# A decoder step on eight cores: the first weight tile in two transfers, the K weights loaded and split ahead of the Q units, and both layer norms computed relative to the mean of their first four tiles

## What was changed

There are three edits, and the mathematics of the result is the same in all.

- **Start.** B 0's weights come in two transfers on ACT's queue: the first two k tiles (128 KB, semaphore `s_first`), then the other six. B 1's load is issued right behind them and not behind the first x cast. ACT casts the first part ahead of x 0, and the rest behind x 1. DVE follows. The four matmuls on zeros behind the dt step of k = 1 are gone.
- **K weights.** A list `LOADS` sets the order of the loads: K 0 comes ahead of Q 0. Its slot of the ring is therefore filled as the first of SP's waiting loads, and Q 4's load, which now uses it next, waits until K 0's low part is written. ACT casts K 0 behind `first_tap(2)` of the third convolution, DVE subtracts behind `conv(2, 18)`. K 1 is cast behind `keep_q(6)`.
- **Layer norms.** PE sums the first four tiles while the fifth to eighth units run. DVE subtracts their mean m4 from tiles 0 to 4, and prepares tiles 5 to 7 as `ALPHA * x - m4`, so that each needs one addition when its unit ends. ACT squares the tiles as they come, POOL adds up the squares of tiles 0 to 5. Behind the last unit PE sums `racc` (tiles 4 and 5), tiles 6 and 7, then three tiles of squares. DVE computes the rest mean d (tiles 0 to 3 sum to zero by now), d squared, and the variance as the mean square less d squared. Subtraction of d is done by DVE for tiles 0 and 1, by POOL for tiles 2 to 7 in three pairs. Scale and shift: DVE for tiles 2 and 5, ACT for the six others. The squares lie in the gates' buffer and no longer over `mix`.

The diff, cut to what the prediction speaks of:

```diff
+LOADS = ([n for n in range(U_Q)] + [U_K] + [n for n in range(U_Q, U_K)] + [n for n in range(U_K + 1, N_UNIT)])
+FIRST_W = 2
-CENTRE = ((0, 1), (1, 2), (2, 4), (4, 6), (6, 8))
+FIRST = 4
+ADDED = 12
+CENTRE = ((0, 2), (2, 4), (4, 5))
+BY_VECTOR = (2, 5)
...
-            for u in range(RING, N_UNIT):
+            for u in LOADS[RING:]:
                 load(u)
...
                     step_of_dt(k)
-                    if k < 2:
+                    if k == 0:
                         zeros(BRIDGE)
...
-                    if k == lag:
-                        pe.wait_ge(s_wl, n + 1)
+                    if n == 0 and k == lag:
+                        pe.wait_ge(s_wl, 1)
+                    if k == lag + (FIRST_W if n == 0 else 0):
+                        pe.wait_ge(s_wl, split_done(U_B + n))
...
+            def sums(l, o, n):
+
+                total, squares = PS[:, 6, 256:256 + W], PS[:, 7, 0:W]
+                if n == FIRST:
+                    pe.wait_ge(s_acc, ADDED * l + 3)
+                    if l:
+                        pe.wait_ge(s_rstd, 5)
+                    mm(PS[:, 6, 0:W], ones, racc, start=True, stop=True).then_inc(s_mean, 1)
+                if n == KT - 1:
+                    pe.wait_ge(s_acc, ADDED * l + 4)
+                    mm(total, ones, racc, start=True, stop=False)
+                    pe.wait_ge(*evacuated(o + n - 1))
+                    mm(total, ones, res[:, n - 1, :], start=False, stop=False)
                     pe.wait_ge(*evacuated(o + n))
+                    mm(total, ones, res[:, n, :], start=False, stop=True).then_inc(s_mean, 1)
+                    pe.wait_ge(s_acc, ADDED * l + 9)
+                    mm(squares, ones, sqs[:, 0, :], start=True, stop=False)
+                    pe.wait_ge(s_sqs, 6 * l + 6)
+                    for m in (n - 1, n):
+                        op = mm(squares, ones, sqs[:, m, :], start=False, stop=(m == n))
+                    op.then_inc(s_var, 1)
...
             act.dma_start(wdt, wdt_in).then_inc(s_w[0], 16)
-            load(U_B)
+            act.dma_start(first[:, 0:cut_at], w_in[U_B - 1, :, 0:cut_at]).then_inc(s_first, 16)
+            act.dma_start(first[:, cut_at:], w_in[U_B - 1, :, cut_at:]).then_inc(s_w[place[U_B]], 16)
+            load(U_B + 1)
...
             first_tap(2, 18)
+            split_w(U_K)
             conv_silu(2, bown[:, 2, :])
...
-                if n in (KT - 3, KT - 1):
-                    split_w(U_K + (n == KT - 1))
+                if n == KT - 2:
+                    split_w(U_K + 1)
...
+                for n in range(KT - 3, KT):
+                    act.wait_ge(*evacuated(o + n))
+                    fn(sqs[:, n, :], res[:, n, :], ACT.Square).then_inc(s_sqs, 1)
+                act.wait_ge(s_rstd, 5 * l + 4)
+                fn(nrm[:, 2, :], nrm[:, 2, :], ACT.Sqrt, bias=small[:, 0:1]).then_inc(s_std, 1)
+                for n in BY_SCALAR:
...
+            def residual(l, x, out, done):
+
+                for n in range(FIRST + 1):
+                    stt(res[:, n, :], x(n), ALPHA, out(n), ALU.mult, ALU.add).then_inc(done, 1)
+                dve.wait_ge(s_mean, 2 * l + 1)
+                ts(nrm[:, 0, :], PS[:, 6, 0:W], 1.0 / (128 * FIRST), None, ALU.mult).then_inc(s_rstd, 1)
...
+                for n in range(FIRST + 1, KT):
+                    stt(res[:, n, :], x(n), ALPHA, nrm[:, 0, :], ALU.mult, ALU.subtract).then_inc(s_ctr, 1)
+                for n in range(FIRST + 1, KT):
+                    dve.wait_ge(s_ctr, 7 * l + n - 1)
+                    tt(res[:, n, :], res[:, n, :], out(n), ALU.add).then_inc(done, 1)
...
                 for n in range(KT):
+                    if n in (2, 4, 6):
+                        dve.wait_ge(s_acc, ADDED * l + 9 + n // 2)
                     tt(res[:, n, :], res[:, n, :], nrm[:, 3, :], ALU.mult).then_inc(s_nd, 1)
...
+            def centre(l):
+
+                pool.wait_ge(s_rstd, 5 * l + 2)
+                for lo in (2, 4, 6):
+                    if lo == 6:
+                        pool.wait_ge(s_sqs, 6 * l + 6)
+                    tt(res[:, lo:lo + 2, :], res[:, lo:lo + 2, :], nrm[:, 0:1, :].to_broadcast([128, 2, W]),
+                       ALU.subtract).then_inc(s_acc, 1)
```

More of the change, by code:

```diff
@@ L100 @@
 OBANKS = 5
-CENTRE = ((0, 1), (1, 2), (2, 4), (4, 6), (6, 8))
+FIRST = 4
+ADDED = 12
+CENTRE = ((0, 2), (2, 4), (4, 5))
+BY_VECTOR = (2, 5)
+BY_SCALAR = tuple(n for n in range(KT) if n not in BY_VECTOR)
 C_ID, C_TRI, C_KEEP, C_FAR, C_ONE, C_LIVE, C_ROW = 0, 128, 256, 384, 512, 640, 650
@@ L288, in build @@
         block = ctx.enter_context(nc.Block())
-        place, loads, before = [], [], []
-        for u in range(N_UNIT):
+        place, loads, before = {}, {}, {}
+        for i, u in enumerate(LOADS):
             n = (u - U_GATE) % len(s_w)
             further = u >= U_GATE and n >= RING
-            at = n if further else (U_GATE + n if u >= U_GATE else u) % RING
-            earlier = [v for v in range(u) if place[v] == at]
-            place.append(at)
-            loads.append(len(earlier) + 1)
-            before.append(earlier[-1] if earlier else U_GATE - 1 if further else None)
+            at = n if further else (U_GATE + n if u >= U_GATE else i) % RING
+            earlier = [v for v in LOADS[:i] if place[v] == at]
+            place[u] = at
+            loads[u] = len(earlier) + 1
+            before[u] = earlier[-1] if earlier else U_GATE - 1 if further else None
         def tile_at(u):
@@ L307, in split_at, with split_done, set_user @@
             return (spare[:, 0], spare[:, 1]) if u == U_B + 2 else (wh[:, i % SETS], wl[:, i % SETS])
+        def split_done(u):
+            return SPLIT.index(u) + 2
+        def set_user(u):
+            i = SPLIT.index(u)
+            if u == U_B + 2 or i < SETS:
+                return None
+            return U_B if u == U_K else SPLIT[i - SETS]
         def loaded(u):
@@ L768, in _ @@
                 out_units(O_OUT + n, [U_OUT + n], mix, (lambda i: (s_mix, i + 1)) if n == 0 else None)
-            mean(0, O_OUT)
-            variance(0)
+                sums(0, O_OUT, n)
             for n in range(KT):
@@ L778, in _ @@
                           (lambda i: (s_hid, i + 1)) if n == 0 else None)
-            mean(1, O_DOWN)
-            variance(1)
+                sums(1, O_DOWN, n)
         @block.scalar
@@ L790, in split_w @@
                 act.wait_ge(*loaded(u))
-                if i >= SETS and u != U_B + 2:
-                    act.wait_ge(s_unit, SPLIT[i - SETS] + 1)
+                if set_user(u) is not None:
+                    act.wait_ge(s_unit, set_user(u) + 1)
                 nc.scalar.copy(split_at(u)[0], tile_at(u)).then_inc(s_wh, 1)
@@ L1392, in _ @@
                 tt(tmp[:, n % 2, :], bank(O_SSM + n, U_SSM + 2 * n + 2), gT[:, n, :], ALU.mult).then_inc(s_bev, 1)
[L1393 to L1399 removed]
+            def residual(l, x, out, done):
[3 more added lines that the diff above has]
+                ts(nrm[:, 0, :], PS[:, 6, 0:W], 1.0 / (128 * FIRST), None, ALU.mult).then_inc(s_rstd, 1)
+                dve.wait_ge(s_rstd, 5 * l + 1)
+                dve.wait_ge(*evacuated((O_DOWN if l else O_OUT) + FIRST))
                 for lo, hi in CENTRE:
@@ L1546, in _ @@
             add_up(1, O_DOWN)
+            add_rest(1, O_DOWN)
+            centre(1)
 def _tile(w):
```

111 lines of the change are left out of this document (64 added, 47 removed).

## The program it belongs to

```python
proj = x @ w_in                                   # z, x/B/C, dt, q, k, v, gates
xbc, conv_state = causal_dwconv(xbc, ...)         # width 4, then silu
y, h_last = ssd_scan(xs, dt, a, B, C, h0)         # Mamba-2 scan, 32 heads, 4 groups
ssm_out  = gated_rms_norm(y + xs * d_skip, z, w) @ w_ssm_br
attn_out = attend(q, k, v, bias) @ w_attn_br      # stick-breaking attention, 16 heads, 4 key heads
mixed = sigmoid(g_ssm) * ssm_out + sigmoid(g_attn) * attn_out
x = layer_norm(ALPHA * x + mixed @ w_out, ln1_g, ln1_b)
hid = square(relu(x @ w_up))                      # 1024 -> 4096
x = layer_norm(ALPHA * x + hid @ w_down, ln2_g, ln2_b)

def layer_norm(x, g, b):
    mu = mean(x, -1); var = mean(square(x - mu), -1)
    return (x - mu) * rsqrt(var + 1e-5) * g + b
```

## Where the time went without the edit

| | us |
|---|---|
| three runs | 682.45, 684.79, 728.49 |
| median | 684.79 |
| the profiled execution | 682.04 |
| span of its slowest core (core 5) | 680.2 |
| spans of its eight cores | 676.4 to 680.2 |
| PE busy in the span | 664.1 (98%) |
| DVE, ACT, POOL busy | 325.9, 325.0, 199.2 |

### Its profile

The page is one execution under the profiler, slowest core; times in us unless marked ns, Lnnn a source line. Parts: engine busy times, 40 slices in busy tenths (PEclk is TensorE's granted clock), DMA queues, the critical chain, the costliest instruction groups (busy, mean ns, idle before and its releaser), DMA issues.

```text
span 680.2 us, 12867 instructions; the slowest of 8 cores (676.4 to 680.2 us)
## 1 busy us (share of the span) xinstructions
PE 664.1 (98%) x5330; PEld 639.7 (94%) x5330; DVE 325.9 (48%) x528; ACT 325.0 (48%) x531; POOL 199.2 (29%) x309
## 2 busy tenths in 40 slices
PE   8999999999999999999999999999999999999995
PEld 7799989999999999999999999999999989999994
DVE  2457452044788787777778787763020130000003
ACT  3455504035787877788887777775100021110002
POOL 0025204412333435344434535443101102220000
PEclk9999999999999999999999999999999999999999
DMA  8762832344222222212222222229999959999910
GB/s 214 235 183 63 231 113 86 101 93 121 75 82 78 78 83 82 65 34 74 82 83 79 78 82 82 70 82 309 332 328 328 294 166 294 301 290 296 293 41 32
DMA packets 36121, 102.65 MB, mean 151 GB/s; under 512 B 4928, under 2 KB 12512, under 8 KB 36064
## 3 DMA queue, kind: packets, MB, share of 16 engines
q1 hardware_dynamic: 28912, 93.29, 44.2%
q0 software_dynamic: 2112, 5.27, 2.7%
q10 hardware_dynamic: 5040, 3.28, 1.6%
HBM read 98.83 MB, written 2.99 MB: 150 GB/s over the span
## 4 chain that ended last, share of the span: by engine, by line
PE 91%; DMA 4%; DVE 2%; ACT 2%; issue 0%; ACTq 0%
PE PS L717 30%; PE PS L387 13%; PE PS L388 13%; PE PS L389 12%; PE PS L416 6%; PE PS L422 5%; PE PS L648 4%; DMA ring<-w 3%; PE PS L615 2%; PE PS L632 2%; DMA work<-x 1%; ACT work L785 1%; PE PS L763 1%; PE PS L537 1%; PE PS L593 1%; PE PS L595 1%
## 5 line engine op out<-in xcount | busy, mean ns | idle before, releaser
L387 PE MATMUL PS<-xh,wh 128*128 128x342 f32 x552 | 182.4, 330 | 4.3 <-DVE wl L1087 4.0
L388 PE MATMUL PS<-xl,wh 128*128 128x342 f32 x552 | 176.3, 319 | 0.0
L389 PE MATMUL PS<-xh,wl 128*128 128x342 f32 x552 | 175.8, 318 | 0.0
L785 ACT ACTIVATE work<-work 128x1024 f32<-128x1024 f32 (+4 forms) x83 | 75.1, 913 | 131.9 <-DVE work L1401 109.6
L387 PEld LDWEIGHTS PS<-xh,wh 128*128 128x128 f32 x552 | 104.0, 188 | 8.8 <-issue 5.1
L388 PEld LDWEIGHTS PS<-xl,wh 128*128 128x128 f32 x552 | 104.1, 189 | 0.0
L389 PEld LDWEIGHTS PS<-xh,wl 128*128 128x128 f32 x552 | 103.9, 188 | 0.0
L1105 DVE SCALAR_TENSOR_TENSOR xs<-raw,convp_sb,xs 128x1028 f32<-128x1028 f32 x60 | 82.6, 1376 | 2.7 <-ACT xs L785 1.0
L1420 DVE SCALAR_TENSOR_TENSOR work<-work,PS 128x129 f32<-128x129 f32 x8 | 2.3, 290 | 111.1 <-PE PS L717 111.1
L416 PE MATMUL PS<-xo,ring 128*128 128x129 f32 (+1 forms) x448 | 54.1, 276 | 0.1
L416 PEld LDWEIGHTS PS<-xo,ring 128*128 128x128 f32 x448 | 52.0, 191 | 0.7 <-issue 0.7
(11 more groups left out here) (214 smaller groups left out, 1120.2 us busy)
## 6 DMA issues: line engine op xcount, KB each, us to landing
ring<-w SPq DMA_DIRECT2D x90, 512.0 KB, 5.7
late<-w SPq DMA_DIRECT2D x72, 512.0 KB, 5.9
work<-x SPq DMA_DIRECT2D x4, 513.0 KB, 11.7
big<-x SPq DMA_DIRECT2D x4, 513.0 KB, 17.9
big<-cum_scr SPq DMA_DIRECT2D x16, 128.0 KB, 2.9
ring<-w ACTq DMA_DIRECT2D x2, 512.0 KB, 10.4
kT_v<-h ACTq DMA_DIRECT2D x16, 64.0 KB, 2.6
hl<-hlast POOLq DMA_DIRECT2D x16, 64.0 KB, 3.5
```

The costliest lines, as they stand in the source:

```text
L387: mm(out, w_hi, hi, start=start, stop=False)
L388: mm(out, w_hi, lo, start=False, stop=False)
L389: return mm(out, w_lo, hi, start=False, stop=stop)
L785: return nc.scalar.activation(out, in_, f, **kw)
```

## On the chip

New time over old: 0.9893, so faster.

| | before | after |
|---|---|---|
| median of the runs, us | 683.43 (10 runs) | 676.11 (9 runs) |
| ratio, 95% interval | | 0.9893 [0.9882, 0.9903] |
| the profiled execution | 682.04 | 675.28 |
| span of its slowest core (5) | 680.2 | 672.9 |

The account below looks back on a forecast made before the run. The prediction took the kernel as the sum of PE's work; start 0.9, K weights 1.6 and norms 3.0 gave 5.5 us (2.5 to 7.7), hence a forecast of 677.5 us, range 673.5 to 683.

Parts of the forecast that it names:

- What bounds the kernel: Whole kernel: the sum of PE's work; gains only at the start, one K wait and two norms, all else moving rigidly.
- The start: Up to about 23 us: 0.9 us won, ends 0 and 1.75, with B 1 sent right behind B 0.
- gains nothing by itself: Start: a first product near 12.5 wins nothing, because dt step 2 needs x 2, which is not sent earlier.
- The even share of the queues for x 2: Start: B 1's 512 KB and x 2 share the transfers evenly, making x 2 0.9 us late.
- The K weights: Between Q 7 and K 0: loading K 0 earlier removes PE's wait; 1.6 us won, between 1.0 and 1.65.
- The norms: Two layer norms: earlier reciprocal and shorter chain win 1.5 us each, 3.0 for both, ends 1.5 and 4.3.
- POOL's price: Norms: POOL's three subtractions take 1.675 + 0.87 + 1.675 us, the first and third slowed by DVE's two-input instructions.
- the signs named ahead: Changed profile: x 2's cast near 16.0, dt step 4 near 22, POOL's subtractions 0.9 to 1.7 us, DVE waiting half a us.
- The rival with all lower prices: Whole kernel: 7.7 us and more won if B 1 fits into queue gaps; 674, medians to 676; chance 0.10.
- the likeliest case: Whole kernel: the forecast itself, 5.5 us won and 677.5 us; chance 0.58.
- The rival by the clock: Start: PE stands longer before x 2, its clock falls to 1.2 GHz; no faster, up to 684.5 us; chance 0.05.
- the conditions that would have told the forecast wrong: PE waiting for a Q-stretch load, x 2 over 2 us late, POOL's squares after T + 0.7, or clock under 1.00 before the last stretch.

Follow-up runs that it names:

- The runs with one half of the edit each: Changed kernel with B 0 in one transfer: ratio 0.9936; changed kernel with B 1's load behind x 0's cast: 682.78, 684.85, 755.97 and 770.82 us.
- the dead sum: Changed kernel plus an unused two-input DVE addition of 1,024 columns ahead of d squared in each norm: 679.94 us, one run.
- the dead product: Changed kernel plus an unused one-input DVE product of 1,024 columns by a constant, ahead of d squared in each norm: 679.69 us, one run.

## Looking back

### Why the prediction came out as it did

**What bounds the kernel**: right. The stretch of 461 us and the 115 us moved rigidly, and on core 5 all of the 7.3 us is at the four places named.

**The start, 0.9 forecast, 1.41 on core 5 (1.55 on the mean)**: the step that failed is that the first product's time "gains nothing by itself" and that x 2 decides. In both kernels dt step 2 follows the first product by 1.60 us (14.08 to 15.68; 13.13 to 14.72), and on all eight cores by 1.58 to 1.61: x 2 was there, and the products in front of it were what it waited for. The first product's 0.95 us came through in full; the other 0.45 came from B 1: 1.12 us of its wait, less the 0.33 and 0.34 of the two new waits. The even share of the queues for x 2, 0.9 us late, did not show: dt step 2 starts before 15.15. What was delayed is B 0's remainder, cast at 14.94 where B 0 whole was cast at 11.72.

The Trainium skill (DMA: Bandwidth & Descriptors, Queues, rings and completion order) says that each DMA engine takes turns between queue rows, a packet at a time; by that an even share by bytes need not hold. The trace does not contradict it, with x 2 there by 14.72 and B 0's second part late at 14.94. Which queue got which share no run here measured. The runs with one half of the edit each show that both halves are needed.

Dt step 4 was forecast near 22 and stands at 21.53. X 2's cast was forecast near 16.0 and stands at 15.68, but for another reason: it stands behind the cast of B 0's second part (14.94 and 0.83 us), and not behind x 2's transfer.

**The K weights, 1.6 forecast, 2.24 on core 5**: the mechanism was right, the wait is gone, and no copy or load in the Q stretch suffers. The term was sized by the end of a row whose end is modelled. Read by starts, Q 7 to K 0 falls from 5.74 to 3.50: the wait of 1.65, 0.35 more inside Q 7's 32 products, and 0.24 by which a product that waits for nothing starts ahead of the modelled end. The upper end of the range (1.65) was thus too low for core 5. But the step that failed is to take core 5's wait for that of every run: the mean core had 0.63 to give, and the run with this edit alone showed 0.7, less than half of the 1.6 forecast and under its lower end of 1.0.

**The norms, 1.5 each forecast, 1.98 and 1.65**: the step that failed is POOL's price, 1.675 us for its first and third subtraction. The three take 2.32 us together, 0.8 each (the page's row for the six of both norms follows), where the sum had 4.2.

```profile
L1632 POOL TENSOR_TENSOR work<-work 128x258 f32<-128x258 f32 x6 | 4.6, 797 | 13.3 <-DVE work L1466 13.3
```

The chosen rows, L1481's, run beside long DVE instructions. The run with the dead sum shows that such a price occurs (1.65), and only for the subtraction beside the long instruction; in the norm DVE's two-input instructions take 0.29 to 0.55 us beside POOL and there is nothing long to run beside. Of the signs named ahead, POOL's 0.9 to 1.7 us and DVE's half us of waiting for the third subtraction did not show. With 0.8 the chain ends at T + 6.28 and not T + 6.75, and what ends it is ACT's row of six scale-shifts, 2.43 us from 547.57, which the prediction had put beside the multiplications as one last step. Without the contention the prediction's chain won 2.15; it won 1.98. The reciprocal was forecast at T + 2.35 and is at T + 2.49, since the 258 columns took a little more (0.55 for 0.42) beside POOL.

**The sum**: 5.5 with ends 2.5 and 7.7, measured 7.3. Down core 5's trace all four terms erred on the same side: 0.5, 0.6, 0.5 and 0.15 us. By the runs with one edit each the start (1.7 for 0.9) and the norms (4.0 for 3.0) were priced too low and the K weights (0.7 for 1.6) too high. So that the sum came within 1.8 us is in part luck: errors of about 1 us went both ways. The rival with all lower prices ("674, medians to 676") met the median of 676.11 better than the forecast did, and the profiled execution took 675.28; POOL's price in particular was the low one. It had been given 0.10, the likeliest case 0.58.

**The rival by the clock** did not occur in the change, where PE stands for 0.80 us ahead of the first product (for up to 1.67 us on core 3); the granted clock stays at 1.00. It was near the right place, though not at it: it had the stand between the first product and x 2, and the falls came behind stands ahead of the first product (one transfer) and ahead of B 1's (a late B 1), within the first 30 us. On four cores with one transfer it took what the early load wins. Its price has a slip that changes nothing: from the forecast of 677.5 to 698.5 us it would need some 21 us of work at the low clock, not 19. The Trainium skill (TensorE: Matmul & The Clock Gate, Part 1) has an idle TensorE drop to half its clock and win it back by sustained work; the stretches at 0.50 of those two kernels, and of the one without products on squares, agree.

None of the conditions that would have told the forecast wrong came true: PE waits for no load in the Q stretch, x 2 isn't 2 us late, and POOL's squares are through at T + 0.1 (forecast the same).

### What to carry over

Take a wait's worth between the starts of the two products around it, never up to a modelled end, and on every core: the slowest core of one execution is often the slowest because of that very wait (K 0 here: 6.65 us on core 5, 5.02 on the mean). A price from a contended row holds for as long as its neighbour on the other engine runs: before using it, look at how long the neighbour's instructions are at the new place. Before saying that a step waits for a transfer, look whether the engine had been busy right up to it: dt step 2 never waited for x 2. Where a start is cut up to begin earlier, move what comes next too, since PE then stands in front of the late piece, and that wait, with the clock behind it, can cost more than was won.

### What the runs showed of the hardware

- A POOL subtraction of 258 columns that starts while a long DVE instruction runs ends 0.59 to 0.60 us behind that instruction's end: 1.65 us beside a two-input one of 1.22 us, 1.11 beside a one-input one of 0.68 us, 0.85 in the change. DVE's next instruction of 129 columns then takes 0.83 us and not 0.29, and ends 0.15 us behind POOL's.
- The granted clock fell from 1.00 to 0.50 on some cores and not on others behind the same stand of PE ahead of the first up product: on none of the eight behind 1.10 us (the change), on one behind 1.84 (the subtraction on DVE), on four behind 1.98 (the dead product), on five behind 2.52 (the dead sum) and on five behind 2.87 (no products on squares). At the start it fell behind 2.81 us (B 0 in one transfer, core 0) and 4.61 us (B 1's load behind the x cast, core 0) and stayed behind 1.67 us (the change, core 3). Why the same program keeps the clock on one core and loses it on another stays open.
- The wait for a transfer at the same instruction differs between the eight cores by up to 2.3 us (the K units before: 4.39 to 6.65 us), though all run the same program.
